# Dilated attention: queries, outputs and denominators kept by position modulo 4, and 37 instead of 48 value blocks loaded

**Profiler page.** How to read it: one execution, slowest core, us unless ns; L and a number is a source line. 1 busy time by engine, 2 the same in 40 slices (tenths; PEclk the granted TensorE clock), 3 DMA queues, 4 the chain that set the end, 5 groups by cost and what they waited for, 6 DMA issues and landing times.

```text
span 1826.6 us, 32143 instructions; the slowest of 8 cores (1803.1 to 1826.6 us)
## 1 busy us (share of the span) xinstructions
PE 1634.4 (89%) x11952; PEld 1115.1 (61%) x11952; DVE 672.7 (37%) x1372; ACT 533.5 (29%) x1016; POOL 70.1 (4%) x138
## 2 busy tenths in 40 slices
PE   5499996996889999867779999999999999999994
PEld 2156562564578888745456666666666666666653
DVE  2212330205634154555420553335543345531157
ACT  2123320111146345555435112221122211123221
POOL 1000010000101000000000000000000000000000
PEclk8699998998989999988989999999999999999997
DMA  9844589893997734588456424424334334244245
GB/s 195 175 133 144 160 164 205 166 148 69 177 184 161 134 97 120 154 186 174 131 107 122 93 52 89 82 58 93 70 70 93 59 81 93 52 88 84 96 123 162
DMA packets 101671, 221.26 MB, mean 121 GB/s; under 512 B 10384, under 2 KB 72336, under 8 KB 96912
## 3 DMA queue, kind: packets, MB, share of 16 engines
q0 software_dynamic: 17488, 111.87, 34.8%
q1 hardware_dynamic: 84032, 107.33, 20.7%
HBM read 287.60 MB, written 43.44 MB: 181 GB/s over the span
## 4 chain that ended last, share of the span: by engine, by line
PE 77%; DMA 11%; DVE 6%; ACT 3%; issue 2%; SPq 1%; POOL 0%; ACTq 0%; DVEq 0%; POOLq 0%
PE bank L1027 25%; PE bank L1058 20%; PE bank L857 5%; PE bank L665 4%; PE bank L652 4%; PE bank L1072 4%; PE bank L742 3%; DMA o_v<-vst 3%; PE bank L637 2%; PE bank L812 2%; DMA vbufA<-v_scr 2%; PE bank L827 2%; DMA xr<-xm_r 2%; DMA kp_scr<-kstb 1%; DMA o_mv<-vmst 1%
## 5 line engine op out<-in xcount | busy, mean ns | idle before, releaser
L1027 PE MATMUL bank<-mixed,w 128*128 128x384 bf16 (+1 forms) x3072 | 453.3, 310 | 18.0 <-DVE mixed L1725 18.0
L1027 PEld LDWEIGHTS bank<-mixed,w 128*128 128x128 bf16 x3072 | 300.2, 98 | 166.4 <-issue 20.1
L1058 PE MATMUL bank<-hid,w 128*128 128x384 bf16 (+1 forms) x2496 | 364.7, 308 | 0.0
L1058 PEld LDWEIGHTS bank<-hid,w 128*128 128x128 bf16 x2496 | 243.3, 97 | 119.3
L1818 DVE TENSOR_TENSOR YA<-YA,bank 128x384 f32<-128x384 f32 (+1 forms) x288 | 138.6, 509 | 408.9 <-PE bank L1058 399.5
L1451 ACT ACTIVATE rl<-bank 128x384 f32<-128x384 f32 (+1 forms) x192 | 87.5, 456 | 583.8 <-PE bank L1027 583.8
L1818 DVE TENSOR_TENSOR YB<-YB,bank 128x384 f32<-128x384 f32 (+1 forms) x288 | 138.3, 508 | 28.5 <-PE bank L1058 19.5
L652 PE MATMUL bank<-hT,wall 128*128 128x384 bf16 (+2 forms) x832 | 131.3, 317 | 15.5 <-DVE hT L1514 15.4
L665 PE MATMUL bank<-wall,hT 128*128 128x512 bf16 x544 | 124.7, 392 | 20.5 <-ACT vst L1153 17.3
L857 PE MATMUL bank<-mixed,wo 128*128 128x256 bf16 (+1 forms) x1024 | 118.8, 275 | 2.7 <-DVE mixed L1683 2.7
L652 PEld LDWEIGHTS bank<-hT,wall 128*128 128x128 bf16 x832 | 82.3, 100 | 62.1 <-issue 28.2
(11 more groups left out here) (154 smaller groups left out, 1260.4 us busy)
## 6 DMA issues: line engine op xcount, KB each, us to landing
w<-w_ff_l POOLq DMA_DIRECT2D x30, 2048.0 KB, 13.0
wall<-w_in_l POOLq DMA_DIRECT2D x32, 512.0 KB, 17.6
x_scr<-Y SPq DMA_DIRECT2D x24, 512.0 KB, 6.8
wo<-w_out_l POOLq DMA_DIRECT2D x16, 512.0 KB, 15.7
x<-xp SPq DMA_DIRECT2D x8, 768.0 KB, 11.1
x<-xm SPq DMA_DIRECT2D x8, 768.0 KB, 7.2
xr<-xm_r SPq DMA_DIRECT2D x12, 512.0 KB, 5.7
xr<-x_scr SPq DMA_DIRECT2D x12, 512.0 KB, 8.5
```

Source lines behind the costliest of these rows:

```text
L1027: m = pe.matmul(out=bk[:, 0:hi - lo], lhsT=w[:, ft, c, :], rhs=self.mixed[:, c, lo:hi], start=(c == 0), stop=(c == 15))
L1058: m = pe.matmul(out=bk[:, 0:hi - lo], lhsT=self.w2[k % 4][:, cc, dc * 128:(dc + 1) * 128], rhs=self.hid[j % 3][:, cc, lo:hi], start=(cc == ...
```

**Starting point.**

| | before |
|---|---|
| time, median of 3 runs | 1818.56 us (1817.6 to 1822.35) |
| span of the profiled execution, slowest core (core 1) | 1826.6 us |
| spans of the 8 cores | 1803.1 to 1826.6 us |
| TensorE busy over the span | 1634.4 us (89%) |
| attention stage, first to last exponential | 500.0 to 602.3 us |
| 557 to 605 us (8 units): TensorE, ScalarE, VectorE busy | 48.00, 30.81, 21.94 us of 48.00 |
| 505 to 515 us: granted TensorE clock | 0.50 |
| 515 to 545 us: granted TensorE clock | 0.99 to 1.00 |
| second load of values (vbufB), last part issued | 520.2 us, median 11.2 us to landing, first read 535.3 us |

**Task.**

```python
DILATED = ((128, 1), (512, 4), (2048, 16))

def dilated_attention_prompt(q, k, v):
    n, t, h, dh = q.shape
    for w, d in DILATED:
        L = t // d
        def to_sub(a):
            return a.reshape(n, L, d, h, dh).transpose(0, 2, 1, 3, 4).reshape(n * d, L, h, dh)
        o, lse = band_attention(to_sub(q), to_sub(k), to_sub(v), w // d)
        outs.append(...)   # back to the order of positions
        lses.append(...)
    return combine_branches(outs, lses)   # softmax over the branches' lse, weighted sum
```

**Modification.** Queries are written by residue: the 1024 positions of a head lie as 4 runs of 256 (residue r, then m = position // 4). Outputs and denominators of a unit accumulate in their banks as 4 runs of 128, and the final division puts them back in the order of positions. So the step-1 batches now address queries, scores, outputs and denominators as 4 runs of 32 (or 64), the step-4 batches read and write them contiguously, and the step-16 batch uses a stride of 4 where it used 16, with the scores of a batch now at a stride of 4 as well. The keys stay by position, and are read with strides as before. Masks are a new tile of 1792 columns with one load of its own, into a weight slot that an output weight used; that weight and two others change places and one of them is loaded later. Of the values, 9 + 12 + 16 blocks are loaded in place of 16 + 16 + 16.

```diff
-                    smm.append((slice(col, col + 128), kT[:, h, kb * 128:(kb + 1) * 128], qT[:, h, i * 128:(i + 1) * 128]))
-                    pvs.append((vb[:, kb, hc], slice(col, col + 128), slice((i - 4 * hf) * 128, (i - 4 * hf + 1) * 128)))
+                    cols = lambda t, j=j, ii=ii: t[:, j * 256:(j + 1) * 256].rearrange("p (r a m) -> p r a m", r=4, a=2)[:, :, ii, :]
+                    smm.append((cols, kT[:, h, kb * 128:(kb + 1) * 128], by_r(qh)[:, :, 32 * i:32 * i + 32]))
+                    pvs.append((vb[:, kb - 7, hc], cols, by_r(ob[:, :])[:, :, 32 * (i - 4 * hf):32 * (i - 4 * hf) + 32]))
...
-                    smm.append((slice(col, col + 128), kT[:, h, 512 * blk + r4:512 * blk + 512:4], qT[:, h, q0 + r4:q0 + 512:4]))
-                    pvs.append((vb[:, 16 + blk * 4 + r4, hc], slice(col, col + 128), slice(r4, 512, 4)))
-            out.append(dict(smm=smm, pvs=pvs, mask=first if hf == 0 else later, inner=256,
-                            den=den[:, :].rearrange("p (l r) -> p r l", r=4)[:, 2 * rp:2 * rp + 2, :]))
+                    cols = lambda t, col=col: t[:, col:col + 128]
+                    smm.append((cols, kT[:, h, 512 * blk + r4:512 * blk + 512:4], by_r(qh)[:, r4, 128 * hf:128 * hf + 128]))
+                    pvs.append((vb[:, 9 + (blk - 1) * 4 + r4, hc], cols, ob[:, 128 * r4:128 * r4 + 128]))
...
-            smm.append((slice(r16 * 32, (r16 + 1) * 32), kT[:, h, r16:2048:16], qT[:, h, q0 + r16:q0 + 512:16]))
-            pvs.append((vb[:, 32 + r16, hc], slice(r16 * 32, (r16 + 1) * 32), slice(r16, 512, 16)))
+            r4, j = r16 % 4, r16 // 4
+            cols = lambda t, r4=r4, j=j: t[:, 128 * r4 + j:128 * r4 + 128:4]
+            smm.append((cols, kT[:, h, r16:2048:16], by_r(qh)[:, r4, 128 * hf + j:128 * hf + 128:4]))
+            pvs.append((vb[:, 21 + r16, hc], cols, cols(ob)))
...
-        if B["inner"] == 32:
-            m = pe.matmul(out=B["den"], lhsT=self.cb("ones"), rhs=p[:, :].rearrange("p (r l) -> p r l", l=32), start=False, stop=True, skip_group_check=True)
...
+        for j, part in enumerate(B["sums"]):
+            m = pe.matmul(out=B["den"], lhsT=self.cb("ones"), rhs=part(p), start=(B["first"] and j == 0), stop=B["last"], skip_group_check=True)
...
-                dve.tensor_tensor(out=self.mixed[:, 8 + B["h"], B["q0"]:B["q0"] + 512], in0=self.bank[B["ob"]][:, :], in1=self.rden[unit % 2][:, :],
+                dve.tensor_tensor(out=self.mixed[:, 8 + B["h"], B["q0"]:B["q0"] + 512].rearrange("p (m r) -> p r m", r=4),
+                                  in0=self.bank[B["ob"]][:, :].rearrange("p (r m) -> p r m", r=4), in1=self.rden[unit % 2][:, :].rearrange("p (r m) -> p r m", r=4),
...
-        sp.dma_start(out=vb[:, 0:16, :], in_=src.rearrange("(b p) c -> p b c", p=128)).then_inc(self.d_v[hp].up(0), 16)
-        sp.dma_start(out=vb[:, 16:32, :].rearrange("p (b r) c -> p b (r c)", r=4), in_=src.rearrange("(b l r) c -> l b (r c)", l=128, r=4)).then_inc(self.d_v[hp].up(1), 16)
-        sp.dma_start(out=vb[:, 32:48, :].rearrange("p r c -> p (r c)"), in_=src.rearrange("(l r) c -> l (r c)", r=16)).then_inc(self.d_v[hp].up(2), 16)
+        sp.dma_start(out=vb[:, 0:9, :], in_=src[896:2048, :].rearrange("(b p) c -> p b c", p=128)).then_inc(self.d_v[hp].up(0), 16)
+        sp.dma_start(out=vb[:, 9:21, :].rearrange("p (b r) c -> p b (r c)", r=4), in_=src[512:2048, :].rearrange("(b l r) c -> l b (r c)", l=128, r=4)).then_inc(self.d_v[hp].up(1), 16)
+        sp.dma_start(out=vb[:, 21:37, :].rearrange("p r c -> p (r c)"), in_=src.rearrange("(l r) c -> l (r c)", r=16)).then_inc(self.d_v[hp].up(2), 16)
```

More of the change, by code:

```diff
@@ L81 @@
 _o = 0
-for _n, _w in [("ones", 128), ("m0", 512), ("m16", 64)]:
+for _n, _w in [("ones", 128)]:
     CB[_n] = (_o, _w)
@@ L85 @@
 CB_W = _o
+MK = {}
+_o = 0
+for _n, _w in [("first", 512), ("near", 512), ("by4", 512), ("by16", 256)]:
+    MK[_n] = (_o, _w)
+    _o += _w
+MK_W = _o
 CF = {}
@@ L95, in _consts @@
     cb = np.zeros((128, CB_W), np.float32)
-    k = np.arange(128)[:, None]
-    q = np.arange(128)[None, :]
     o, w = CB["ones"]; cb[:, o:o + w] = 1.0
[L99 to L109, removed]
     cf = np.zeros((128, CF_W), np.float32)
@@ L118, in _consts, with _masks @@
     return cb, cf
+def _masks(half):
+    mk = np.zeros((128, MK_W), np.float32)
+    k = np.arange(128)[:, None]
+    q = np.arange(128)[None, :]
+    kk = np.arange(128)[:, None, None, None]
+    qq = 4 * np.arange(32)[None, None, None, :] + np.arange(4)[None, :, None, None]
+    ge = np.broadcast_to(kk >= qq, (128, 4, 2, 32)).astype(np.float32)
+    le = np.broadcast_to(kk <= qq, (128, 4, 2, 32)).astype(np.float32)
+    start = ge.copy()
+    start[:, :, 0, :] *= float(half)
+    o, w = MK["first"]; mk[:, o:o + w] = np.concatenate([start.reshape(128, 256), le.reshape(128, 256)], axis=1)
+    o, w = MK["near"]; mk[:, o:o + w] = np.concatenate([ge.reshape(128, 256), le.reshape(128, 256)], axis=1)
+    o, w = MK["by4"]
+    mk[:, o:o + w] = np.concatenate([(k >= q) * float(half), k <= q, k >= q, k <= q], axis=1)
+    o, w = MK["by16"]
+    m = (k <= 64 + np.arange(256)[None, :] // 4).astype(np.float32)
+    m[:64] *= float(half)
+    mk[:, o:o + w] = m
+    return mk
 def _rope_tab(pos):
@@ L204, in _prep @@
         m["cbf"] = cb
+        m["amask"] = _masks(half)
         m["cf32"] = cf
@@ L223, in __init__ @@
         self.cmem_k = di("cmem_k", (128, 4096)); self.cmem_v = di("cmem_v", (128, 4096))
-        self.spool = di("spool", (128, 512)); self.cbf = di("cbf", (128, CB_W)); self.cf32 = di("cf32", (128, CF_W))
+        self.spool = di("spool", (128, 512)); self.cbf = di("cbf", (128, CB_W)); self.amask = di("amask", (128, MK_W)); self.cf32 = di("cf32", (128, CF_W))
         self.cs_d = di("cs", (128, 2, 2052))
@@ L253, in cb, with mk @@
         return self.cbt[:, CB[n][0]:CB[n][0] + CB[n][1]]
+    def mk(self, n):
+        return self.mkt[:, MK[n][0]:MK[n][0] + MK[n][1]]
     def cf(self, n):
@@ L326, in places @@
         self.qT = self.mixed[:, 8:16, :]
-        vA = sb("vbufA", [128, 48, 256], BF16, ws[8])
-        self.vbuf = [vA, sb("vbufB", [128, 48, 256], BF16, H), sb("vbufC", [128, 48, 256], BF16, ws[0]), vA]
+        vA = sb("vbufA", [128, 37, 256], BF16, ws[8])
+        self.vbuf = [vA, sb("vbufB", [128, 37, 256], BF16, H), sb("vbufC", [128, 37, 256], BF16, ws[0]), vA]
+        self.mkt = sb("amask_t", [128, MK_W], BF16, ws[7])
         self.pT = [sb("pT%d" % i, [128, 512], BF16, H + 24576 + 1024 * i) for i in range(4)]
@@ L335, in places @@
         wt = [T + 4096 * i for i in range(8)]
-        self.wo_off = [ws[i] for i in (6, 7, 14, 15, 0, 1, 2, 3, 4, 5, 8, 9, 10, 11, 12, 13)]
+        self.wo_off = [ws[i] for i in (6, 14, 15, 13, 0, 1, 2, 3, 4, 5, 8, 9, 10, 11, 12, 7)]
         self.wo = [sb("wo%d" % i, [128, 2048], BF16, self.wo_off[i]) for i in range(16)]
@@ L514, in add_batches @@
         kT, qT = self.kT, self.qT
-        m0 = self.cb("m0")
-        first = m0[:, 0:256].unsqueeze(1).to_broadcast([128, 2, 256])
-        later = m0[:, 256:512].unsqueeze(1).to_broadcast([128, 2, 256])
+        by4 = self.mk("by4")
+        by_r = lambda ap: ap.rearrange("p (r m) -> p r m", r=4)
+        qh = qT[:, h, 0:1024]
+        ob = self.bank[4 + unit % 2]
         q0 = 512 * hf
@@ L525, in add_batches @@
                 for j, kb in enumerate((7 + i, 8 + i)):
-                    col = (ii * 2 + j) * 128
-                    smm.append((slice(col, col + 128), kT[:, h, kb * 128:(kb + 1) * 128], qT[:, h, i * 128:(i + 1) * 128]))
-                    pvs.append((vb[:, kb, hc], slice(col, col + 128), slice((i - 4 * hf) * 128, (i - 4 * hf + 1) * 128)))
-            mask = m0.rearrange("p (a b) -> p a b", b=256) if (hf == 0 and ip == 0) else later
-            out.append(dict(smm=smm, pvs=pvs, mask=mask, inner=256, den=den[:, ip * 256:(ip + 1) * 256].rearrange("p (a b) -> p a b", b=128)))
+                    cols = lambda t, j=j, ii=ii: t[:, j * 256:(j + 1) * 256].rearrange("p (r a m) -> p r a m", r=4, a=2)[:, :, ii, :]
+                    smm.append((cols, kT[:, h, kb * 128:(kb + 1) * 128], by_r(qh)[:, :, 32 * i:32 * i + 32]))
+                    pvs.append((vb[:, kb - 7, hc], cols, by_r(ob[:, :])[:, :, 32 * (i - 4 * hf):32 * (i - 4 * hf) + 32]))
+            mask = self.mk("first" if hf == 0 and ip == 0 else "near").rearrange("p (a b) -> p a b", b=256)
+            out.append(dict(smm=smm, pvs=pvs, mask=mask, inner=256, den=by_r(den[:, :])[:, :, 64 * ip:64 * ip + 64],
+                            sums=[lambda p, j=j: by_r(p[:, j * 256:(j + 1) * 256]) for j in range(2)]))
         qb = 2 + hf
@@ L537, in add_batches @@
                     col = (ri * 2 + j) * 128
-                    smm.append((slice(col, col + 128), kT[:, h, 512 * blk + r4:512 * blk + 512:4], qT[:, h, q0 + r4:q0 + 512:4]))
-                    pvs.append((vb[:, 16 + blk * 4 + r4, hc], slice(col, col + 128), slice(r4, 512, 4)))
```

(61 more changed lines are left out.)

**Effect.** New time over old: 1.0103, so slower.

The changed kernel is slower: the ratio of its time to that of before is 1.0103, with a 95% interval of 1.0074 to 1.0133. The profiled execution of after spans 1829.4 us on its slowest core (core 2), and 1796.1 to 1829.4 us over the cores. (The plain medians, 1841.15 us over 6 executions after and 1818.08 over 6 before, hold executions in which one die ran at a lower clock; the ratio leaves those out.)

A forecast was written before the change was run, and what follows sets the result against it. The prediction took the attention stage as bound by TensorE. It summed 18 us from 16 units plus 4 for the first values minus 1 for the second to 21 us, giving 1797 us, range 1785 to 1811.

The forecast's parts named there:

- The copies of the queries in their new order lie off the path.: Query stage ahead of the attention: writing the queries in the new order was given no cost in the sum.
- Something for bubbles: Attention units: an allowance taken off the 0.95 to 1.45 us saving, leaving about 1.1 us a unit, 18 us over 16.
- A unit falls by 0.95 to 1.45 us: Attention: contiguous outputs, denominators and step-16 denominator save 0.95 us a unit; the scores would save 2 x 0.25 more.
- the query's stride, not the key's, costs the scores: Step-4 score matmuls: 2 x 0.25 us a unit saved if the query's stride costs that, given two chances in three.
- runs of 32 as the way to the other side: Step-1 batches at the strided pace: 0.24 us more on each of six groups, 1.4 us a unit back; time 1825 us.
- 4 us less wait for the first: Ahead of the attention: 37 blocks in place of 48 take about 4 us off the 8.6 us wait for first values.
- 1 us more for the second: Attention: faster units and the earlier start use up the second values' spare time and may give 1 us back.
- 4 us to spare: Second values, issued last at 520.2 us, were said to have about 4 us of slack before the change.

**Why the prediction was wrong.**

The forecast was 1797 us, 21 us faster, and the kernel became 1.03% slower, interval 0.74 to 1.33%, about 19 us of 1818.

**The main cause: the strided stores of the queries, which the forecast had off the path. The second: the strided division at a unit's end, which it had as free.** These two turn the order of positions into that of residues and back. Alone, with everything else of the kernel before, the strided stores of the queries made it 0.66% slower (interval 0.32 to 1.00%), 12.1 us in the mean over the cores. Written contiguously in the changed kernel (the queries then lie in the wrong order, the work is the same) they brought it from 1.0103 to 1.0020 of before, and the three stages that change from 259.3 to 245.9 us. With the division contiguous instead the ratio was 1.0023, but these stages show only 3.1 us of it, 3.8 of them in the attention less 0.7 elsewhere. With both contiguous, on another chip, it was 0.9937 (0.9903 to 0.9971), 11.0 us less than before in the mean over the cores: a gain, and about half of the 21 us forecast. Each stage was read in one execution, and their sum falls short of the measured mean by about 5 us in the changed kernel; where the rest is lost stays open.

*"The copies of the queries in their new order lie off the path."* This step failed. ScalarE's copy of 384 columns went from 491 to 1879 ns and VectorE's from 551-558 to 1865-2082, as each element goes 512 bytes beyond the last. The rotation held TensorE 7.0 us instead of 3.2, its granted clock was 0.50 for the 4.4 us behind that, and the query projection took 65.4 us instead of 59.8. The queries also reached scratch later, so their last reload was issued 11.1 us after the end of the query projection instead of 5.7 (core 2) and ran into the store of the memory values, whose landing starts VectorE's pooled windows; TensorE's wait for those rose from 13.0 to 20.0 us in the mean over the cores, and was 11.8 with the query stores contiguous. The trace of before had the two places to see: the wait on the rotation (3.2 us), and the store as the releaser of the windows (11.07 us of VectorE's time). I did not look, since the stage is not the attention. The new load of masks beside those transfers is a small part: moved away, the waits for the windows fell only from 20.0 to 18.2 us. The eight transfers of the queries to scratch themselves land no later than before (median 9.5 against 8.6 us on core 2, and below that of before on six of the other seven); the last of them is issued later, 67.3 against 60.0 us after the start of the query projection.

*The division at a unit's end* had no term in the sum. It went from 0.69 to 1.32 us and sits in VectorE's queue ahead of the next unit's masks. With TensorE's matmuls down to 4.5 us a unit, that is on the path: 0.85 us of waiting at most unit boundaries, 9.8 us in the mean over the cores. With the division contiguous 3.6 us were left. "Something for bubbles", about 0.2 us a unit by the forecast's own numbers, was too little by the part that this operation makes.

*A unit falls by 0.95 to 1.45 us; the query's stride, not the key's, costs the scores; runs of 32 as the way to the other side.* The matmuls fell from 5.9 to 4.5 us a unit, the good end of the range, and the scores of step 4 from 0.47 to 0.23 us while their keys kept the stride. The forecast's strongest way to a slower kernel, that the step-1 batches in runs of 32 would run at the strided pace, did not come true: 0.22 us, as contiguous. That is 22 us over 16 units, of which the attention kept 7.6: the division's waits took 9.4 of it, and longer waits for values 1.6. Of the remaining 3.4 us, 2.6 are waits ahead of value matmuls, nearly all on four cores, for which the trace names no releaser; with both orders contiguous the attention had 8.3 us of such waits, and that is a part of why the gain stayed at half of the forecast.

*Of the four loads of values, 4 us less wait for the first and 1 us more for the second.* The first wait did go, from 4.0 us in the mean to nothing, and the fewer blocks are the likely reason: with the query stores contiguous, when the attention starts as early as before, it was nothing too. The second grew from 1.6 to 6.9 us, so that the two together were no gain. The forecast gave the second load 4 us to spare. That was read on one core (landed at 532.0, read at 535.4 us); on five of the other cores TensorE already waited 2.0 to 2.8 us for it. The load stands in SyncE's queue behind five stores of the pooling state that take 12 to 23 us there and do not speed up with the attention. With both orders contiguous and that load issued ahead of them the wait was zero on all cores (8.0 us in the mean without that), so those stores did hold it back, though the whole time did not fall measurably.

These lengths can be held against two pages. The Trainium skill, page "SBUF — State Buffer" (section "Door 1: The DMA port swizzle"), states that accesses are at full rate as long as two or more fall into one 16-byte line. By that rule the stores 512 bytes apart are slow, and the traces agree: 3.8 times the length. By the same rule bf16 elements 8 bytes apart would be free, and here the traces differ: reading the queries at that step made four score matmuls take 0.47 us against 0.23, and the division that writes at that step 1.32 against 0.69.

The Trainium skill, page "PSUM — Partial Sum Buffer" (section "Specifications (TRN2)"), states that any pattern that is not contiguous slows matmuls significantly. For elements 16 bytes apart the trace agrees (0.40 against 0.22 us). For runs of 32 elements it does not: those outputs, denominators and scores took 0.22 us.

**What to carry to other kernels.**

A change of layout that makes one stage contiguous moves the stride to where data enters and leaves that layout. Cost those operations by their own rows, with the step between consecutive elements in bytes, and follow what waits for them, even where their engine looks idle: here ScalarE was 3.8 times slower in its stores and the price was paid by TensorE two stages on, through a transfer. And when TensorE's part of a pipelined loop shrinks, the longest operation in front of the next batch on another engine becomes the limit; look for it before you count the gain.

**What the runs showed of the hardware.**

- A ScalarE copy of 128x384 from PSUM to bf16, written with 512 bytes between consecutive elements, takes 1879 ns, and 490 contiguous; VectorE's two-operand operation 1865 to 2082 against 551 to 558.
- VectorE's division of 128x512 written 8 bytes apart in bf16 takes 1322 ns, contiguous 691.
- Matmuls of 128 columns with a moving operand of 8-byte step take about twice as long as contiguous (0.47 against 0.23 us for four); beside them a stationary operand with the same step costs nothing that shows. Sixteen matmuls of 32 columns took 0.97 us with a stationary operand of 32-byte step and 0.50 with a contiguous one. Runs of 32 columns, in the moving operand and in PSUM, cost nothing that shows.
- After a wait of 7.0 us the granted clock was 0.50 for the next 4.4 us of matmuls, after one of 3.2 us 1.00. After a wait of 18.6 us it was 0.54, near the lower level of 1.2 GHz, for the next 4 us of matmuls, and 1.00 after that: about 2 us on top of the wait. After a wait of 6.0 us in the kernel before it was 0.69 over 4.4 us.
